# Output projection on inputs that are not yet normed, with its weights fetched in the stage before

**Profile.** One profiled execution on the slowest core, in us unless ns is written; L12 is line 12 of the kernel. 1 busy time (PEld: TensorE's weight loads), 2 busy tenths in 40 slices (PEclk: granted clock), 3 DMA queues, 4 the chain that ended last, 5 costly groups with the idle time before them and its releaser, 6 DMA issues. The chain is left out here.

```text
span 1716.9 us, 30837 instructions
## 1 busy us (share of the span) xinstructions
PE 1480.4 (86%) x10126; PEld 785.7 (46%) x10127; DVE 658.0 (38%) x1867; ACT 388.5 (23%) x1014; POOL 217.7 (13%) x292
## 2 busy tenths in 40 slices
PE   3998879989978889867988587878899999999967
PEld 2444556556656666523464232333333334444422
DVE  1423056767646666313344222122223333233324
ACT  2102045444433344430010111111111111111100
POOL 1000200120153222000000211011111111111100
PEclk9999879999989998988979799898999999999989
DMA  7112379878998787733004499999999999566358
GB/s 289 34 25 51 86 247 309 294 255 296 302 234 278 241 269 258 259 135 123 37 7 167 188 410 404 394 396 395 410 390 397 401 403 402 199 241 224 140 230 281
DMA packets 159292, 433.54 MB, mean 253 GB/s; under 512 B 48177, under 2 KB 50258, under 8 KB 132434
## 3 DMA queue, kind: packets, MB, share of 16 engines
q1 hardware_dynamic: 125312, 388.14, 61.6%
q0 software_dynamic: 14688, 38.82, 6.0%
q10 hardware_dynamic: 19186, 5.24, 1.7%
HBM read 409.41 MB, written 37.39 MB: 260 GB/s over the span
## 5 line engine op out<-in xcount | busy, mean ns | idle before, releaser
L2325 PE MATMUL ps_gu<-w_gu,mixT 128*32 128x512 f32 (+2 forms) x1664 | 359.3, 623 | 49.4 <-SPq L2120 48.5
L2325 PEld LDWEIGHTS ps_gu<-w_gu,mixT 128*32 128x32 f32 (+2 forms) x1664 | 124.3, 139 | 279.5 <-issue 250.8
L2342 PE MATMUL ps_y<-w_dn,aT_e 128*32 128x512 f32 (+2 forms) x832 | 175.9, 598 | 4.6 <-DVE aT_e L2267 2.3
L1342 PE MATMUL ps_kT<-ident,k_ring 128*128 128x128 f32 x1024 | 147.7, 288 | 34.6 <-ACT kT_grp L825 24.5
L1342 PEld LDWEIGHTS ps_kT<-ident,k_ring 128*128 128x128 f32 x1024 | 119.1, 148 | 94.1 <-issue 45.8
L2265 DVE TENSOR_TENSOR act_in<-sil,ps_gu 128x256 f32<-128x256 f32 x48 | 20.2, 421 | 276.3 <-ACT sil L2209 276.3
L996 DVE COPY kT_grp<-ps_kT 128x512 f32<-128x512 f32 x128 | 87.9, 687 | 71.2 <-PE ps_kT L1342 70.5
L2164 POOL DMA_INDIRECT kT<-h_dram,idx x50 | 50.8, 1017 | 449.7 <-DVE idx L2241 449.7
L2209 ACT ACTIVATE sil<-ps_gu 128x256 f32<-128x256 f32 x48 | 18.4, 384 | 378.7 <-PE ps_gu L2325 378.7
L825 ACT COPY kT_grp<-ps_kT 128x512 f32<-128x512 f32 x128 | 75.0, 586 | 110.9 <-PE ps_kT L1342 93.0
L2342 PEld LDWEIGHTS ps_y<-w_dn,aT_e 128*32 128x32 f32 (+2 forms) x832 | 55.4, 132 | 92.4 <-issue 84.2
(11 more groups left out here) (504 smaller groups left out, 1909.6 us busy)
## 6 DMA issues: line engine op xcount, KB each, us to landing
k_ring<-in_cache_k SPq DMA_DIRECT2D x256, 256.0 KB
v_ring<-in_cache_v SPq DMA_DIRECT2D x256, 256.0 KB, 4.2
w_gu<-in_w_gate_e SPq DMA_DIRECT2D x64, 1024.0 KB
w_gu<-in_w_up_e SPq DMA_DIRECT2D x64, 1024.0 KB
w_dn<-in_w_down_e SPq DMA_DIRECT2D x64, 1024.0 KB
w_gu<-parts_dram SPq DMA_DIRECT2D x6, 2048.0 KB, 19.1
w_in<-in_w_in SPq DMA_DIRECT2D x8, 1028.0 KB, 18.0
w_gu<-in_w_out SPq DMA_DIRECT2D x1, 4096.0 KB, 17.0
```

What stands on the lines that cost most here:

```text
L1342: last = pe.transpose(ps_kT[:, j % 2, e * PAGE:(e + 1) * PAGE], k_places[n % RING][:, e * DA + j * P:e * DA + (j + 1) * P], m.ident[:, :])
L2325: last = pe.matmul(ps_gu[at, :].rearrange("p (g n) -> p g n", g=2), xgT[:, u, k, at], w_gu[:, place, :, k, :].rearrange("p s g n -> p (s g ...
L2342: last = pe.matmul(ps_y[at, n, :], aT[:, j, at], w_dn[:, place, j, n * 512:(n + 1) * 512].rearrange("p s n -> p (s n)"), start=(j == 0), s ...
```

**Timings so far.**

| what | value |
|---|---|
| time, median of 3 (lowest, highest) | 1717.21 us (1712.35, 1718.19) |
| profiled execution: its time, its span | 1718.6 us, 1716.9 us |
| busy over the span: TensorE, VectorE, ScalarE | 86%, 38%, 23% |
| last products on the cached keys (scores of group 64) | 731.68 to 732.74 us |
| group 63 of the values used | 732.56 to 733.62 us |
| last instruction of the mixers on VectorE | ends 753.59 us |
| fetch of w_out, 4 MB, issue to landing | 17.0 us |
| fetches of the first experts' weights begin | 925.84 us |
| first matmul of the expert stage | 961.09 us |

**Task.**

```python
def rms_norm(x, w):
    y = x * rsqrt(mean(x * x, axis=-1, keepdims=True) + 1e-6)
    return y * w

mix = concatenate([rms_norm(attn, attn_out_norm_w),      # 512 columns
                   rms_norm(ssm, ssm_out_norm_w)], -1)   # 512 columns
x = x + mix @ w_out                                      # w_out 1024 x 1024
h = rms_norm(x, norm_ffn_w)
score = sigmoid(h @ w_router)                            # 1024 x 64
_, idx = top_k(score + router_bias, 8)
g = take(score, idx); g = 2.5 * g / sum(g)
shared = (silu(h @ w_gate_s) * (h @ w_up_s)) @ w_down_s  # width 256
x = x + sum over the chosen experts e of g_e * expert_e(h) + shared
```

**Modification.** The rings of the mixers and the experts' weight ring are now one buffer, so w_out, and the shared expert's gate and up weights, are fetched into it at the end of the mixers, ahead of the stores of the final states. The output projection takes the mixed vector scaled by the norm weights alone; its two halves of K are summed apart in PSUM, and VectorE multiplies each sum by the root of its tokens' mean square as it adds it to x. The mean squares are now one column for each token tile, after the first half tile of the projection. The router's products of tile t-2 stand in the loop of tile t; the ranks stand after the first four products of the shared expert; and the packing of the gates on VectorE moves behind the tables.

```diff
+    PLACE, KT = FOLD * DA, 2 * HP * COLS
+    ring = nc.alloc_sbuf_tensor("ring", [P, 2 * RING * PLACE + KT], F32)
+    m.w_gu = ring[:, :].rearrange("p (s g k n) -> p s g k n", g=2, k=KD, n=DE)
+    m.w_out = ring[:, 0:KD * D].rearrange("p (k n) -> p k n", k=KD)
+    m.w_gu_s = m.w_gu[:, RING_W - 1].rearrange("p g k n -> p (g k n)").rearrange("p (k n) -> p k n", k=KD)
+    m.w_out_in, m.ws_in = nc.alloc_semaphore("w_out_in"), nc.alloc_semaphore("ws_in")
...
+        k_places = [ring[:, i * PLACE:(i + 1) * PLACE] for i in range(RING)]
+        kT_grp = ring[:, RING * PLACE:RING * PLACE + KT].rearrange("p (i j n) -> p i j n", i=2, j=HP)
+        v_places = [ring[:, (RING + i) * PLACE + KT:(RING + i + 1) * PLACE + KT] for i in range(RING)]
...
+                sp.wait_ge(kT_mm, HP * N_GRP)
+                sp.wait_ge(sc_mm, N_GRP)
+                sp.dma_start(m.w_out, a["w_out"][0].rearrange("(k p) n -> p k n", p=P)).then_inc(m.w_out_in, 16)
+                sp.wait_ge(v_used, N_GRP - 1)
+                for i, name in enumerate(("w_gate_s", "w_up_s")):
+                    sp.dma_start(m.w_gu_s[:, :, i * DE:(i + 1) * DE], a[name][0].rearrange("(k p) n -> p k n", p=P)).then_inc(m.ws_in, 16)
                 sp.wait_ge(fin_sb, 1)
...
-                sp.dma_start(w_out[:, :, :], a["w_out"][0].rearrange("(k p) n -> p k n", p=P)).then_inc(w_in_e, 16)
+                sp.dma_start(ffn_row[:, :], a["norm_ffn_w"][0].partition_broadcast(P)).then_inc(misc_in, 16)
                 sp.dma_start(w_router[:, :, :], a["w_router"][0].rearrange("(k p) n -> p k n", p=P)).then_inc(misc_in, 16)
-                sp.dma_start(w_gu_s[:, :, 0:DE], a["w_gate_s"][0].rearrange("(k p) n -> p k n", p=P)).then_inc(ws_in, 16)
-                sp.dma_start(w_gu_s[:, :, DE:2 * DE], a["w_up_s"][0].rearrange("(k p) n -> p k n", p=P)).then_inc(ws_in, 16)
-                sp.dma_start(w_dn_s[:, :, :], a["w_down_s"][0].rearrange("(k p) n -> p k n", p=P)).then_inc(ws_in, 16)
-                sp.dma_start(ffn_row[:, :], a["norm_ffn_w"][0].partition_broadcast(P)).then_inc(misc_in, 16)
...
-                for i in range(2):
-                    act.activation(sq[i][:, :, :], m.mixT[:, 4 * i:4 * i + 4, :], ACT.Square).then_inc(sq_done, 1)
+                for k in range(8):
+                    act.activation(sq[k // 4][:, k % 4, :], m.mixT[:, k, :], ACT.Square).then_inc(sq_done, 1)
                 act.wait_ge(ms_done, 1)
-                act.activation(inv, inv, ACT.Sqrt).then_inc(root_done, 1)
...
+                for i in range(2):
+                    for k in range(4 * i, 4 * i + 4):
+                        c = m.col["mix_out"] + k
+                        dve.wait_ge(sq_done, k + 1)
+                        dve.tensor_scalar(m.mixT[:, k, :], m.mixT[:, k, :], m.columns[:, c:c + 1], None, ALU.mult).then_inc(mix_done, 1)
+                    tt(sq[i][:, 0:2, :], sq[i][:, 0:2, :], sq[i][:, 2:4, :], ALU.add)
+                    dve.drain()
+                    tt(sq[i][:, 0, :], sq[i][:, 0, :], sq[i][:, 1, :], ALU.add).then_inc(added, 1)
                 dve.wait_ge(ms_mm, 1)
-                for i in range(2):
-                    dve.tensor_scalar(inv[:, i, 0:SEQ], ps[:, i, :], 1.0 / DA, EPS, ALU.mult, ALU.add)
-                    last = dve.tensor_scalar(inv[:, i, SEQ:T], ps[:, 2, i * T_S:(i + 1) * T_S], 1.0 / DA, EPS, ALU.mult, ALU.add)
-                last.then_inc(ms_done, 1)
+                dve.tensor_scalar(inv[:, 0, 0:2 * PT], ps[:, 6, 0:2 * PT], 1.0 / DA, EPS, ALU.mult, ALU.add)
+                dve.tensor_scalar(inv[0:T_S, 0, 2 * PT:], ps[0:T_S, 6, 2 * PT:2 * TT], 1.0 / DA, EPS, ALU.mult, ALU.add).then_inc(ms_done, 1)
                 dve.wait_ge(root_done, 1)
-                dve.reciprocal(inv, inv)
-                dve.drain()
-                for k in range(8):
-                    c = m.col["mix_out"] + k
-                    dve.scalar_tensor_tensor(m.mixT[:, k, :], m.mixT[:, k, :], m.columns[:, c:c + 1], inv[:, k // 4, :],
-                                             ALU.mult, ALU.mult).then_inc(mix_done, 1)
+                dve.reciprocal(inv[:, 2, 0:2 * PT], inv[:, 1, 0:2 * PT])
+                dve.reciprocal(inv[0:T_S, 2, 2 * PT:], inv[0:T_S, 1, 2 * PT:])
                 dve.wait_ge(misc_in, 32)
                 dve.wait_ge(x_again, 16 * TT)
                 for t in range(TT):
                     n = rows(t)
-                    dve.wait_ge(o_mm, t + 1)
-                    tt(m.xres[0:n, t, :], m.xres[0:n, t, :], ps[0:n, 3 + 2 * (t % 2):5 + 2 * (t % 2), :].rearrange("p a n -> p (a n)"), ALU.add).then_inc(x1_done, 1)
+                    for half in range(2):
+                        x1 = m.xres[0:n, t, half * 512:(half + 1) * 512]
+                        dve.wait_ge(o_mm, 2 * t + half + 1)
+                        for i in range(2):
+                            dve.drain()
+                            last = dve.scalar_tensor_tensor(x1, ps[0:n, 2 + 2 * half + i, :], inv[0:n, 2, 2 * t + i:2 * t + i + 1], x1, ALU.mult, ALU.add)
+                        last.then_inc(x1_done, 1)
...
                dve.tensor_reduce(gsum[:, 0, :], gate[:, :, :], AX.X, ALU.add)
-                tt(m.pick[:, :, :, 3], over_experts(tok_f[:, 3, :]), ranked[:, :, :], ALU.subtract)
...
-                tt(actT[:, 0, SEQ:T], actT[:, 0, SEQ:T], ps[:, 1, 64:64 + T_S], ALU.mult).then_inc(act_done, 1)
-
...
                 ts(m.use_tab[:, :, 1], order_i[:, :], RING_W - 1, None, ALU.bitwise_and)

+                tt(m.pick[:, :, :, 3], over_experts(tok_f[:, 3, :]), ranked[:, :, :], ALU.subtract)
...
+                tt(actT[:, 0, SEQ:T], actT[:, 0, SEQ:T], ps[:, 1, 64:64 + T_S], ALU.mult).then_inc(act_done, 1)
...
+                def mean_squares():
+
+                    pe.wait_ge(added, 2)
+                    for t in range(TT):
+                        for i in range(2):
+                            last = pe.matmul(ps[0:rows(t), 6, 2 * t + i:2 * t + i + 1], sq[i][:, 0, cols(t)], m.ones[:, 0:1], start=True, stop=True)
+                    last.then_inc(ms_mm, 1)
+
...
+                def router(t):
...
+                def ranks():
+
+                    pe.wait_ge(mask_done, 1)
...
+                    last.then_inc(rank_mm, 1)
+
+                def entries():
+
+                    pe.wait_ge(cum_done, 1)
...
+                    last.then_inc(exp_mm, 1)
+
+                def shared(f, i, ks, part):
+
+                    for k in ks:
+                        w = w_gu_s[:, k, i * DE + f * P:i * DE + (f + 1) * P]
+                        if part == 0:
+                            last = pe.matmul(ps[:, 4 * f + 2 * i, :], w, hT[:, k, 0:SEQ], start=(k == 0), stop=(k == KD - 1))
+                        else:
+                            last = pe.matmul(ps[:, 4 * f + 1, i * 64:i * 64 + T_S], w, hT[:, k, SEQ:T], start=(k == 0), stop=(k == KD - 1))
+                    return last
+
+                pe.wait_ge(m.w_out_in, 16)
                 for t in range(TT):
                     n = rows(t)
-                    if t >= 2:
-                        pe.wait_ge(x1_done, t - 1)
                     for half in range(2):
-                        for k in range(8):
-                            last = pe.matmul(ps[0:n, 3 + 2 * (t % 2) + half, :], m.mixT[:, k, cols(t)], w_out[:, k, half * 512:(half + 1) * 512],
-                                             start=(k == 0), stop=(k == 7))
-                    last.then_inc(o_mm, 1)
+                        if t >= 1:
+                            pe.wait_ge(x1_done, 2 * (t - 1) + half + 1)
+                        for i in range(2):
+                            for k in range(4 * i, 4 * i + 4):
+                                if t == 0 and half == 0:
+                                    pe.wait_ge(mix_done, k + 1)
+                                last = pe.matmul(ps[0:n, 2 + 2 * half + i, :], m.mixT[:, k, cols(t)], w_out[:, k, half * 512:(half + 1) * 512],
+                                                 start=(k % 4 == 0), stop=(k % 4 == 3))
+                        last.then_inc(o_mm, 1)
+                        if t == 0 and half == 0:
+                            mean_squares()
                     if t >= 1:
                         transposes(t - 1)
+                    if t == 1:
+                        pe.wait_ge(misc_in, 32)
+                    if t >= 2:
+                        router(t - 2)
                 transposes(TT - 1)
-                pe.wait_ge(misc_in, 32)
-                pe.wait_ge(hT_done, 2 * TT)
-                for t in range(TT):
-                    n = rows(t)
-                    for k in range(KD):
-                        last = pe.matmul(ps[0:n, 7, t * NE:(t + 1) * NE], hT[:, k, cols(t)], w_router[:, k, :], start=(k == 0), stop=(k == KD - 1))
-                    last.then_inc(r_mm, 1)
-                pe.wait_ge(ws_in, 48)
-                for f in range(2):
-                    if f == 1:
-
...
-                    for i, bank in ((0, 4 * f), (1, 4 * f + 2)):
```

(120 more changed lines are left out.)

**After the run.** The edit saved 1.3% of the run time.

The changed kernel took 1694.78 us in the median of 4 runs (1690.75 to 1696.31) against 1717.12 us (1712.35 to 1718.19) of the kernel before. The ratio is 0.9872, with a 95% interval of 0.9845 to 0.9898: faster, by about 22 us.

What follows compares the result with a forecast made beforehand. Where the change acts, the kernel was taken to be bound by a chain between TensorE and VectorE, not DMA. Gains of 22 us up to the router's end and 3 us behind it made 25 us: 1692 us, range 1685 to 1701 us.

Steps and rivals of the forecast that it cites:

- the lead-in: Third stage's start to first projection product: projection could start about 2.5 us into the stage, 27 us earlier.
- The fetch in the cache stage: End of the mixers: w_out lands near 750 us, in time for the projection; small state stores may hold the barrier 1 us.
- 1 us at the barrier: Mixers' end: small state stores, coming after the early-fetched weights, may hold the barrier for 1 us.
- What comes back in the projection loop: Costs added to the loop: mean squares 2.5 us, one VectorE wait 2.5 us, two router tiles of 3.2 us each.
- one wait on VectorE: Projection loop, after the second tile: 2.5 us lost, since each half's sums now have one place.
- two router tiles: Ahead of the last projection tile: 3.2 us each added there, and taken off the tail.
- The router's price: Router products moved into the projection loop: 3.2 us a tile, a fifth of 15.8 us.
- the tile standing in the wait: One more router tile fills the 4.75 us wait before the last transposes, gaining some 2 us.
- Up to the router's end: Third stage from its start through the router: 22 us gained in all.
- The part behind the router: Shared expert and tables: TensorE's work unchanged, the 4.26 us wait for table entries goes, 3 us of it gained.
- The expert stage: After the third stage: tables ready 12 us earlier within that stage, but the ring was already full; only a shift.
- The rival, routers that pull the clock down for the projection: Projection loop: clock at half, 160 instructions 0.86 instead of 0.43 us, 69 us more, near 1761 us; chance of slower 0.03.

**Why the prediction was right, and where its terms were off.**

The forecast was 1692 us, 25 us less than before, in a range of 1685 to 1701 us. The kernel took 1694.8 us, and 1687.9 us on another occasion (before: 1717.1 and 1714.3 us).

**The main cause.** The gain is made in the third stage, which mixes and routes: it takes 167.0 us where it took 197.3 us, and 167.0 and 197.1 us when both kernels were traced again. Its largest term is the lead-in, the time from the stage's start (ScalarE's first square) to TensorE's first product of the output projection. Before, TensorE's first projection product stood 29.7 us after the stage's start, behind sums of squares, a reciprocal over 128 x 1152 and eight scalings; after, 1.4 us. That term needs two parts of the change together: norms on the sums, and the earlier fetch of w_out. With the norms put back ahead of the projection alone it was 29.6 us again; with the fetch put back into the third stage alone it was 20.8 us, the first product then waiting 25.4 us for w_out. Each of these undid more than half of the stage's gain: 17.7 and 16.8 us of 30.2 us. Put back alone, the old order of routing (all router products after the projection) also cost 16.8 us. The three sum to 51 us, more than 30.2, because parts of the gain need two of them at once: of the lead-in alone, 19.3 us are lost when either the norms or the fetch is put back, and so stand in the sum twice.

**The lead-in, forecast to become 27 us shorter: right.** It became 28.3 us shorter.

**The fetch in the cache stage, forecast to be free but for 1 us at the barrier: right, and the 1 us did not come.** w_out was issued at 745.3 us, as the last products on the cached keys ended, and landed 13.3 us later, 8.8 us ahead of the stage. The stage starts 4.2 us after the mixers' last sums begin in both kernels.

**What comes back in the projection loop, forecast at about 11 us: near in sum, wrong in its parts.** The forecast had 2.5 us for the mean squares, 2.5 us for one wait on VectorE and 6.4 us for two router tiles (a router tile is the router's products for one tile of 128 tokens). The loop grew by 12.8 us: 2.1 us of mean squares, 4.5 us in three waits (2.70, 0.88 and 0.88 us), 3.8 us for two router tiles, and 2.4 us since the first 64 projection instructions took 32.3 us, not 30.0 us. The waits were undersized because the root's factor makes two VectorE instructions of each half tile: four of them took 3.24 us where one sum for the whole tile had taken 1.21 us, and with plain sums in the changed kernel one wait of 1.63 us stood in place of the three. The router tiles were oversized, since they were priced at a lower clock than the loop's, as the next paragraph shows.

**The router's price, forecast at 3.2 us a tile: the mis-sized term.** It was a fifth of the 15.78 us that the router's five tiles took before, and they ran at half clock. The windows of the kernel before (busy us of TensorE matmul, weight load, VectorE, ScalarE, GpSimd; granted clock as a share of 2.4 GHz, DMA share, GB/s) over the projection and over the router:

```profile
790.00:858.00 68.00, 68.00 (x177) 29.69 (x176) 17.65 (x26) 5.41 (x12) 0.00 (x0) 1.00 0.08 31
864.00:882.00 18.00, 16.63 (x88) 16.36 (x88) 6.76 (x13) 0.00 (x0) 0.00 (x0) 0.51 0.07 15
```

And those of the changed kernel, over most of its loop and over the last two router tiles:

```profile
806.00:856.00 50.00, 47.55 (x148) 22.32 (x149) 17.52 (x27) 4.06 (x9) 0.00 (x0) 1.00 0.08 32
863.00:870.00 7.00, 6.46 (x40) 6.19 (x40) 6.39 (x13) 0.00 (x0) 0.00 (x0) 0.50 0.18 39
```

Of the three router tiles that run ahead of the last transposes, two lie inside that first window and the third just behind it, where the granted clock was 1.00 too. At 1.00 (2.4 GHz) a router tile took 1.90 us; behind the wait of 4.75 us before, and of 5.20 us after, it was 0.51 and 0.50 (1.2 GHz), and a tile took 3.2 and 2.8 us. So three tiles ran cheaper by the move, and one of them stands where TensorE had waited. Yet that wait was not shortened but stood at 5.20 us, since VectorE's sums into x of the last tile took longer, as its timelines before and after show:

```profile
860.47 1.20 DVE L1782 TENSOR_TENSOR xres<-xres,ps_e 64x1024 f32<-64x1024 f32 x1
```

```profile
857.59 3.21 DVE L1795 SCALAR_TENSOR_TENSOR xres<-ps_e,inv_mix,xres 64x512 f32<-64x512 f32 x4
```

The stretch from the last projection product to the router's end fell by 9.0 us, where the forecast allowed 8.4 us (6.4 + 2): the router's products behind the transposes fell by 10.2 us (15.78 to 5.57), a wait of 0.95 us ahead of them went, and 2.2 us came back between the last projection product and the last transposes. So VectorE's longer sums took back what the tile standing in the wait was forecast to gain (2 us). Up to the router's end the stage gained 24.5 us. The forecast counted 22 us there, though its own terms (27, less 11.4, plus 8.4) add up to 24, or 23 with its 1 us at the barrier.

The Trainium skill, on the page "TensorE: Matmul & The Clock Gate", section "Part 1: The HAM clock gate", says that the default state of the clock is throttled and that activity releases it. The trace agrees in the fall after TensorE's waits of 4.75 and 5.20 us. It also shows the clock still at 0.51 over the whole of the router's stretch of 15.78 us before the change, though TensorE was at work through it; there the measurement decides.

**The part behind the router, forecast at 3 us: undersized.** It gained 5.7 us. TensorE's wait of 4.26 us for the entries of the expert tables went in full, not by 3 us, and its products on them took 2.35 us, not 4.01 us. With the old routing order put back alone, a wait of 4.27 us and 3.73 us of entries returned.

**The expert stage, forecast to shift only: not contradicted.** The forecast had the tables 12 us earlier within the third stage. The first fetch of expert weights, which follows them, came 38.9 us earlier counted from that stage's start and 8.7 us earlier counted from its end. It was issued 43.9 us ahead of its first product in the changed kernel (35.2 us before the change), without a gain that can be told from drift, the movement of one kernel's parts from execution to execution: from VectorE's first selection in it to the end it took 749.6 and 756.1 us in two traces of the changed kernel, 756.9 and 758.9 us in two of the kernel before.

**The rival, routers that pull the clock down for the projection (near 1761 us): refuted.** From the first router tile to the last projection product the granted clock was 1.00. The lower clock of the first 64 projection instructions (0.72, then 0.92) lies ahead of any router product. With all router products put back behind the loop, the clock fell instead: it was 0.89 over one tile's projection, which took 15.70 us and not 14.0 us, behind a wait of 2.61 us.

**The total.** The stage gained 5 us more than the sum said (30.2 against 25 us), yet the median moved by 22.3 us, on another occasion by 26.4 us. So the close hit of the time owes something to luck. By their 95% intervals the two measurements allow a gain of 17.5 to 26.6 us and of 15.1 to 34.3 us; the stage's 30.2 us lie outside the first and inside the second. The single parts put back agree better: with the norms, the fetch or the order of routing put back alone the stage was 12.6, 13.5 and 13.5 us shorter than the 197.3 us before, and the medians were 11.3, 14.0 and 14.5 us below 1719.9 us. Everything outside the stage moved between 1513.1 and 1524.9 us over eight traces. The four with the early fetch average 1521.0 us and the four without it 1517.3 us, but the two groups overlap (1515.3 to 1524.9 and 1513.1 to 1519.6 us). The medians show no such cost: with the fetch late and with the old order of routing but the fetch early, the stage took 183.8 us in both, and the kernels 1705.9 and 1705.5 us. Whether the changed kernel loses some 4 to 8 us outside the stage is left open; these runs can't separate that from the drift.

**What to carry to other kernels.**

When a stage begins with one engine preparing its whole input, look for a factor that can be applied to the sums instead, and check at once what ends the next wait: here w_out would have ended the wait at 20.8 us, and norms on the sums with the new order of routing, but without the earlier fetch, gained 13.5 us in the stage, not 30.2 us. Price small products by the granted clock of the place to which they are moved, not by the row where they stand now. And compare a stage by its own length when spans drift: here the stage's start moved by 16 us between two traces of one kernel, and its length by less than 0.2 us.

**What the runs showed of the hardware.**

The third stage's length repeated to 0.2 us between traces while its start moved by 16 us in two traces of one kernel; the median of the kernel before was 1717.1, 1719.9 and 1714.3 us on three occasions. The first 64 projection instructions took 32.3 us right after the stage's start in the changed kernel, with a granted clock of 0.72 in the first 9.6 us and 0.92 in the 22.5 us after the mean squares; they took 30.0 us before, at 0.92 over the whole of them, when 11.2 us of column sums and a wait of 16.3 us lay ahead. A reciprocal of 128 x 1152 in float32 took 7.35 us of the lead-in, where a scaled product of 128 x 576 took 0.74 us.
